# A sparse-attention layer with another threshold search: 256 group maxima as bounds, ten halvings in place of sixteen, and the 256th score picked from the eight largest below the upper bound

**Profiler page.** One profiled execution on the slowest core, in us unless ns is written; L12 is line 12 of the kernel. 1 busy time (PEld: TensorE's weight loads), 2 busy tenths in 40 slices (PEclk: granted clock), 3 DMA queues, 4 the chain that ended last, 5 costly groups with the idle time before them and its releaser, 6 DMA issues.

```text
span 1689.2 us, 26057 instructions; the slowest of 8 cores (1680.6 to 1689.2 us)
## 1 busy us (share of the span) xinstructions
PE 1508.2 (89%) x7128; PEld 643.9 (38%) x7128; DVE 1059.0 (63%) x1668; ACT 957.1 (57%) x1759; POOL 543.8 (32%) x689
## 2 busy tenths in 40 slices
PE   4988888898999989889998999889887899996998
PEld 2433433343434434333343344333323343333343
DVE  3412487758767776887687857988858656642211
ACT  1121356654766876566768875668785957741110
POOL 1133344434523434634234122452203411115110
PEclk9999999999999999999999999999997999998899
DMA  6999957796879777479984786477773596565797
GB/s 119 152 176 174 183 97 116 125 192 115 128 130 154 137 131 153 79 120 174 174 142 82 132 152 124 81 125 116 129 149 83 94 140 112 100 133 115 108 154 150
DMA packets 63067, 221.70 MB, mean 131 GB/s; under 512 B 7120, under 2 KB 7376, under 8 KB 62928
## 3 DMA queue, kind: packets, MB, share of 16 engines
q0 software_dynamic: 53424, 186.34, 69.0%
q1 hardware_dynamic: 9504, 33.70, 6.1%
HBM read 389.55 MB, written 16.78 MB: 241 GB/s over the span
## 4 chain that ended last, share of the span: by engine, by line
PE 42%; ACT 18%; DVE 17%; issue 12%; DMA 8%; POOL 2%; ACTq 1%; DVEq 1%; SPq 0%; POOLq 0%
PE pp L708 9%; PE pp L720 9%; PE pp L736 8%; ACT maskb L1046 8%; PE pp L881 4%; DVE sc L1326 3%; DVE maskb L1360 3%; DMA fw<-ffn_up 3%; ACT R L1037 2%; DMA fw<-ffn_down 2%; PE pp L868 2%; PE pp L903 2%; PE pp L789 2%; ACT sm L1048 2%; DMA xs<-x 2%
## 5 line engine op out<-in xcount | busy, mean ns | idle before, releaser
L708 PE MATMUL pp<-hT,fw 128*128 128x512 bf16 x1408 | 350.2, 385 | 33.8 <-DMA fw<-ffn_up 12.8
L720 PE MATMUL pp<-hT,fw 128*128 128x512 bf16 x1408 | 348.6, 385 | 0.0
L736 PE MATMUL pp<-gT,fw 128*128 128x512 bf16 x1408 | 330.8, 385 | 17.3 <-DMA fw<-ffn_down 11.8
L1451 POOL DMA_DIRECT2D fw<-ffn_up x176 | 98.5, 560 | 477.0 <-PE pp L720 386.7
L1037 ACT ACTIVATE R<-pp,wabs 128x512 f32<-128x512 f32 (+3 forms) x320 | 187.5, 623 | 90.2 <-DVE sc L1326 56.6
L1326 DVE SCALAR_TENSOR_TENSOR sc<-R,wsgn,sc 128x512 f32<-128x512 f32 (+3 forms) x280 | 220.1, 802 | 22.9 <-ACT R L1037 10.0
L1046 ACT ACTIVATE maskb<-sc,sm 128x384 bf16<-128x384 f32 (+13 forms) x154 | 201.4, 1308 | 54.3 <-DVE sm L1366 50.3
L708 PEld LDWEIGHTS pp<-hT,fw 128*128 128x128 bf16 x1408 | 130.9, 98 | 204.7 <-issue 65.8
L736 PEld LDWEIGHTS pp<-gT,fw 128*128 128x128 bf16 x1408 | 133.6, 99 | 189.2 <-issue 45.1
L720 PEld LDWEIGHTS pp<-hT,fw 128*128 128x128 bf16 x1408 | 133.7, 99 | 165.8 <-issue 22.6
L956 ACT ACTIVATE th<-pp 128x512 f32<-128x512 f32 x118 | 70.2, 595 | 171.3 <-PE pp L708 171.0
(11 more groups left out here) (184 smaller groups left out, 2056.3 us busy)
## 6 DMA issues: line engine op xcount, KB each, us to landing
fw<-ffn_up POOLq DMA_DIRECT2D x176, 512.0 KB, 6.7
fw<-ffn_down POOLq DMA_DIRECT2D x88, 512.0 KB, 6.8
mw<-mix_w POOLq DMA_DIRECT2D x46, 512.0 KB, 7.9
mw<-mix_w POOLq DMA_DIRECT2D x56, 384.0 KB, 6.6
xs<-x SPq DMA_DIRECT2D x32, 512.0 KB, 10.3
x<-xs SPq DMA_DIRECT2D x16, 512.0 KB, 8.3
out<-xs SPq DMA_DIRECT2D x16, 512.0 KB, 6.5
mw<-mix_w POOLq DMA_DIRECT2D x4, 400.0 KB, 6.3
```

Source lines behind the costliest of these rows:

```text
L708: mm = e.matmul(bank(b), lhsT=wv[:, c, :], rhs=hT[:, c, :], start=c == 0, stop=c == 7)
L720: mm = e.matmul(bank(b), lhsT=wv[:, c, :], rhs=hT[:, c, :], start=c == 0, stop=c == 7)
L736: mm = e.matmul(bank(b), lhsT=fslot[i % FW_SLOTS][:, q % 16 * 128:q % 16 * 128 + 128], rhs=gT[:, f, :], start=f == 0, stop=f == 21)
L1451: e.dma_start(out=fslot[i % FW_SLOTS], in_=up_d[k][:, 2048 * j:2048 * j + 2048]).then_inc(d_fw[i % FW_SLOTS], 16)
```

**Timings so far.**

| | before |
|---|---|
| time, median of 3 runs (lowest to highest) | 1689.43 us (1689.0 to 1689.71) |
| span of the profiled execution, slowest core | 1689.2 us |
| TensorE (PE) busy | 1508.2 us, 89% |
| VectorE (DVE) busy | 1059.0 us, 63% |
| ScalarE (ACT) busy | 957.1 us, 57% |
| GpSimd (POOL) busy | 543.8 us, 32% |
| longest waits of PE: score matmuls (L835) for ACT R L1037 | 24.0 us in 26 waits |
| PE waits at the first norm (L683), for DVE L1157 | 18.4 us, once |
| PE L708 for the loads of the up weights; L736 for those of the down weights | 12.8 us; 11.8 us |
| first and last start of the mask writes (L1379) | 225.0 us and 1461.8 us |

**Reference program.**

```python
score = jnp.einsum('bqhs,bqh->bqs', jax.nn.relu(dots), wib) * idx_scale   # 8 index heads, 64 wide
score = jnp.where(causal[None], score, -jnp.inf)
_, sel = lax.top_k(score, topk)                                          # topk = 256 keys of each query
ks, vs = gather(k, sel), gather(v, sel)
logits = jnp.einsum('bqhd,bqkd->bqhk', qb, ks) * scale                   # 8 heads, shared keys and values
p = jax.nn.softmax(jnp.where(valid[:, :, None, :], logits, -jnp.inf), axis=-1)
out = jnp.einsum('bqhk,bqkd->bqhd', p, vs)
...
x = x + 0.5 * swiglu(rms_norm(x, ffn1_norm), ffn1_w1, ffn1_w3, ffn1_w2)  # d_model 1024, d_ff 2816
x = x + merged @ w_out                                                   # the mixing step
x = x + 0.5 * swiglu(rms_norm(x, ffn2_norm), ffn2_w1, ffn2_w3, ffn2_w2)
```

**Patch.** The bounds of the search were the smallest causal score and the largest score, each from a pass over the tile. Now one pass takes the maxima of 256 groups (t//2 neighbours each, and the rest folded in with a maximum of two operands). The lower bound is the smallest of these maxima, the upper bound the eighth largest. Ten halvings follow in place of sixteen; the first ten keep their engines, so seven lie on ScalarE and three on VectorE. Then three steps are new. `hi` forms both ends of the interval, and ScalarE takes one more counting pass against the upper end, whose signs it also leaves in `maskb`. `ab` multiplies (score - lower end) by those signs, into a float32 tile. `m8` takes the eight largest of it and picks the one whose rank is still missing. The mask is then written with the picked gap in addition to the lower end, as a two-step comparison. The costs and steps of the scheduler are changed with it. The new tiles `above` and `tops` take 8 KB and 1 KB of each partition, and the SBUF reserved for DMA descriptors is set to 4096 bytes of each partition. The diff leaves out the names of two semaphores.

```diff
@@ -17,7 +17,7 @@
 NT = 16
 NF = 22
 EPS = 1e-6
-NIT = 16
+NIT = 10
 TOPK = 256
 NEG = -1.0e30
 PI = float(np.pi)
@@ -217,9 +217,9 @@
     def search():
         for t in range(NT):
             span = (t + 1) * 128
-            yield [("tile", t)], ("br", t, 0), [("dve", span * 0.00105 + 0.5 if t >= 2 else 0.2)], None
+            yield [("tile", t)], ("br", t, 0), [("dve", span * 0.00105 + 0.9 if t >= 2 else 0.2)], None
             if t >= 2:
-                yield [("br", t, 0)], ("br", t, 1), [("dve", span * 0.00105 + 1.0)], None
+                yield [("br", t, 0)], ("br", t, 1), [("dve", 1.9)], None
             turned = [("mx", t - 1, len(mask_units(t - 1)) - 1)] if t else []
             if t >= 2:
                 for it in range(NIT):
@@ -228,8 +228,12 @@
                         yield need, ("cn", t, it), [("act", span * 0.00083 + 1.1)], None
                     else:
                         yield need, ("cn", t, it), [("dve", span * 0.00104 + 0.8)], None
-            need = [("cn", t, NIT - 1) if t >= 2 else ("br", t, 0)] + turned
-            yield need, ("mk", t), [("dve", span * 0.0006 + 0.5)], None
+            if t >= 2:
+                yield [("cn", t, NIT - 1)], ("hi", t), [("dve", 0.3), ("act", span * 0.00083 + 0.4)], None
+                yield [("hi", t)], ("ab", t), [("dve", span * 0.00104 + 0.4)], None
+                yield [("ab", t)], ("m8", t), [("dve", span * 0.00104 + 1.0)], None
+            need = [("m8", t) if t >= 2 else ("br", t, 0)] + turned
+            yield need, ("mk", t), [("dve", span * 0.0006 + 0.3)], None
 
     def mask_turn():
         for t in range(NT):
@@ -508,7 +512,7 @@
 
 
 def build_nc():
-    nc = bass.Bass("TRN2", target_bir_lowering=False)
+    nc = bass.Bass("TRN2", target_bir_lowering=False, dynamic_dma_scratch_size=4096)
 
     def din(name, shape, dt=F32):
         return nc.dram_tensor(name, list(shape), dt, kind="ExternalInput").ap()
@@ -548,6 +552,8 @@
         ypT = keep("ypT", 2048, BF16).rearrange("p (g t) -> p g t", g=4)
         scb = keep("sc", 4096, F32)
         maskb = keep("maskb", 2048, BF16)
+        above = keep("above", 2048, F32)
+        tops = keep("tops", 256, F32)
         mT = keep("mT", 2048, BF16)
         Eb = keep("E", 2048, BF16)
         Rr = [keep("R%d" % i, 512, F32) for i in range(3)]
@@ -596,10 +602,12 @@
         poolb, pools = cst[:, 24:28], cst[:, 28:32]
         gq, gk = cst[:, 32:96], cst[:, 96:160]
         invf, icnt = cst[:, 160:192], cst[:, 192:208]
-        mhalf, pow2, half_at = cst[:, 208:224], cst[:, 224:241], cst[:, 241:256]
+        mhalf, rank8, pow2, half_at = cst[:, 208:216], cst[:, 216:224], cst[:, 224:241], cst[:, 241:256]
         ssk, rk, ssq, rq, ptmp = sm[:, 0:4], sm[:, 4:8], sm[:, 8:16], sm[:, 16:24], sm[:, 24:40]
         lo, mid, cnt, tmp, rng, cnta, side = (sm[:, 40 + i:41 + i] for i in range(7))
         steps = sm[:, 48:49 + NIT]
+        top8, near8, pick8 = sm[:, 60:68], sm[:, 68:76], sm[:, 76:84]
+        hib, cnth, rank, gapv = (sm[:, 84 + i:85 + i] for i in range(4))
 
         def bank(b, n=512):
             return pp[:, b * 512:b * 512 + n]
@@ -1048,6 +1057,11 @@
                     e.activation(out=side, in_=cnta, func=AF.Sign, scale=-1.0, bias=half_at[:, t - 2:t - 1]).then_inc(a_cnt, 1)
                     e.wait_ge(a_cnt, 2 * acts(t, it) + 2)
                     e.activation(out=mid, in_=side, func=AF.Identity, scale=steps[:, it + 1:it + 2], bias=mid).then_inc(a_mid, 1)
+                elif kind == "hi":
+                    t = step[1]
+                    span = (t + 1) * 128
+                    e.wait_ge(v_hi, t - 1)
+                    e.activation(out=maskb[:, 0:span], in_=sc[t % 2][:, 0:span], func=AF.Sign, scale=-1.0, bias=hib, accum_out=cnth).then_inc(a_side, 1)
                 elif kind == "mx":
                     t, i, b = step[1:]
                     g0, g1 = mask_units(t)[i]
@@ -1334,7 +1348,15 @@
                         c += 1
                         e.wait_ge(v_c, c)
                         if t >= 2:
-                            e.tensor_reduce(out=lo, in_=sc[t % 2][:, 0:span - 128], axis=AX.X, op=ALU.min).then_inc(v_c, 1)
+                            deep = t // 2
+                            rest = span - 256 * deep
+                            if deep > 1:
+                                e.tensor_reduce(out=tops, in_=sc[t % 2][:, 0:256 * deep].rearrange("p (g r) -> p g r", r=deep), axis=AX.X, op=ALU.max).then_inc(v_c, 1)
+                            else:
+                                e.tensor_copy(out=tops, in_=sc[t % 2][:, 0:256]).then_inc(v_c, 1)
+                            c += 1
+                            e.wait_ge(v_c, c)
+                            e.tensor_tensor(out=tops[:, 0:rest], in0=tops[:, 0:rest], in1=sc[t % 2][:, span - rest:span], op=ALU.max).then_inc(v_c, 1)
                             c += 1
                         else:
                             e.memset(lo, -1.0e29).then_inc(v_c, 1)
@@ -1342,10 +1364,11 @@
                         marks["lo"] = c
                     else:
                         e.wait_ge(v_c, marks["lo"])
-                        e.tensor_reduce(out=tmp, in_=sc[t % 2][:, 0:span], axis=AX.X, op=ALU.max).then_inc(v_c, 1)
+                        e.tensor_reduce(out=lo, in_=tops, axis=AX.X, op=ALU.min)
+                        e.max(out=top8, in_=tops).then_inc(v_c, 1)
                         c += 1
                         e.wait_ge(v_c, c)
-                        e.tensor_tensor(out=rng, in0=tmp, in1=lo, op=ALU.subtract).then_inc(v_c, 1)
+                        e.tensor_tensor(out=rng, in0=top8[:, 7:8], in1=lo, op=ALU.subtract).then_inc(v_c, 1)
                         c += 1
                         e.wait_ge(v_c, c)
                         e.tensor_scalar(out=steps, in0=pow2[:, 0:NIT + 1], scalar1=rng, scalar2=None, op0=ALU.mult).then_inc(v_c, 1)
@@ -1364,19 +1387,47 @@
                     c += 1
                     e.wait_ge(v_c, c)
                     e.scalar_tensor_tensor(out=mid, in0=mid, scalar=steps[:, it + 1:it + 2], in1=tmp, op0=ALU.subtract, op1=ALU.add).then_inc(v_mid, 1)
+                elif kind == "hi":
+                    t = step[1]
+                    e.wait_ge(v_mid, dves(t, NIT))
+                    e.wait_ge(a_mid, acts(t, NIT))
+                    e.tensor_tensor(out=hib, in0=mid, in1=steps[:, NIT:NIT + 1], op=ALU.add).then_inc(v_hi, 1)
+                    e.tensor_tensor(out=lo, in0=mid, in1=steps[:, NIT:NIT + 1], op=ALU.subtract).then_inc(v_c, 1)
+                    c += 1
+                    marks["lo"] = c
+                elif kind == "ab":
+                    t = step[1]
+                    span = (t + 1) * 128
+                    e.wait_ge(v_c, marks["lo"])
+                    e.wait_ge(a_side, t - 1)
+                    e.tensor_scalar(out=rank, in0=cnth, scalar1=float(2 * TOPK - span), scalar2=0.5, op0=ALU.add, op1=ALU.mult)
+                    e.scalar_tensor_tensor(out=above[:, 0:span], in0=sc[t % 2][:, 0:span], scalar=lo, in1=maskb[:, 0:span], op0=ALU.subtract, op1=ALU.mult).then_inc(v_c, 1)
+                    c += 1
+                    marks["ab"] = c
+                elif kind == "m8":
+                    t = step[1]
+                    span = (t + 1) * 128
+                    e.wait_ge(v_c, marks["ab"])
+                    e.max(out=near8, in_=above[:, 0:span]).then_inc(v_c, 1)
+                    c += 1
+                    e.wait_ge(v_c, c)
+                    e.scalar_tensor_tensor(out=pick8, in0=rank8, scalar=rank, in1=near8, op0=ALU.is_equal, op1=ALU.mult).then_inc(v_c, 1)
+                    c += 1
+                    e.wait_ge(v_c, c)
+                    e.tensor_reduce(out=gapv, in_=pick8, axis=AX.X, op=ALU.add).then_inc(v_c, 1)
+                    c += 1
+                    marks["gap"] = c
                 elif kind == "mk":
                     t = step[1]
                     span = (t + 1) * 128
-                    if t >= 2:
-                        e.wait_ge(v_mid, dves(t, NIT))
-                        e.wait_ge(a_mid, acts(t, NIT))
-                        e.tensor_tensor(out=lo, in0=mid, in1=steps[:, NIT:NIT + 1], op=ALU.subtract).then_inc(v_c, 1)
-                        c += 1
-                        marks["lo"] = c
-                    e.wait_ge(v_c, marks["lo"])
                     if t:
                         e.wait_ge(p_mx, MASKS_TO[t - 1])
-                    e.tensor_scalar(out=maskb[:, 0:span], in0=sc[t % 2][:, 0:span], scalar1=lo, scalar2=None, op0=ALU.is_ge).then_inc(v_mk, 1)
+                    if t >= 2:
+                        e.wait_ge(v_c, marks["gap"])
+                        e.tensor_scalar(out=maskb[:, 0:span], in0=sc[t % 2][:, 0:span], scalar1=lo, scalar2=gapv, op0=ALU.subtract, op1=ALU.is_ge).then_inc(v_mk, 1)
+                    else:
+                        e.wait_ge(v_c, marks["lo"])
```

(7 more changed lines are left out.)

**Forecast.** TensorE was taken to bound the kernel, 1508.2 us busy of 1689.2 us. Half of 33 us late idle time plus some 6 us for ScalarE's sooner answers made 22 us, hence 1667 us, 8 in 10 between 1645 and 1690 us.

**After the run.** Run time went up by 0.69%.

The changed kernel takes 1702.35 us (median of 12 runs), the kernel before 1690.53 us on the same chips; the ratio is 1.0069 with a 95% interval of 1.0052 to 1.0086. Some 12 us are lost, where 22 us of gain were forecast. In some executions the cores of one die show a lower granted clock and take longer; all ratios here are of the others, so they differ a little from the quotient of the medians.

The account below looks back on a forecast made before the run.

Parts of the forecast that it names:

- TensorE bounds the kernel, and the change can only take back its idle time: Whole kernel: TensorE busy 1508.2 us of the 1689.2 us span; the search uses none, so only TensorE idle time can return.
- The work and the latency of the search: Search of 14 tiles: ScalarE loses some 60 us, VectorE about level; about 11 us less latency a tile, 110 to 150 us.
- Half of 33 us of late idle time comes back: TensorE's late idle time: with an earlier mask, waits can lie under the seventh block; half of 33 us returns.
- two late gaps: TensorE idle 20 us between 1200 and 1300 us, and 13 us between 1500 and 1560 us at chunk 3's merge and norm.
- ScalarE answers score matmuls sooner, 6 us: ScalarE, relieved of search work, answers score and attention matmuls sooner, for some 6 us of gain.
- The way to the other side: Rebuilt order crowds VectorE; new float32 passes delay probability and residual steps: 1697 us; slower in all had chance 0.11.

**Why the prediction was wrong.**

The prediction was 1667 us (1645 to 1690), faster with a chance of 0.81; measured are 1702.35 us, 0.7% slower.

**The main cause: the order of all engines was drawn anew, and worse.** The scheduler orders every engine by estimated costs, and the change alters those. With all the new work but each shared step in its old place, the kernel takes 1684.57 us, 0.9979 times the time before. With the order that came with the change it is 1.0069 times. The order thus costs 1.0069 / 0.9979 = 1.009, some 15 us, and in the old order the new search gives back some 3.5 us (0.21% of 1690). Two runs bear it out from the other sides: the kernel before, with one scheduler cost 0.05 us higher, takes 1729.27 us (ratio 1.0259); the changed kernel with one scheduler cost 0.05 us lower, and so with its order redrawn, takes 1689.86 us (ratio 1.0010). The order here includes a choice that the scheduler makes with it, which of the 176 activations of the feed-forward blocks have a VectorE step more: 58 before, 50 in the changed kernel, 51 in its redrawn order.

**"TensorE bounds the kernel, and the change can only take back its idle time": the first half right, the second failed.** TensorE stays 89% busy with the same 7128 matmuls. But a redrawn order can also add idle time. On core 3, busy and span give 182.4 us idle after (1700.9 - 1518.5) and 171.0 us before (1681.8 - 1510.8), 11 us more; the other 8 us are more busy time for the same matmuls. The mean granted clock of that core fell from 0.969 to 0.964 too; but with the new work in the old order it is 0.964 there as well, at a span of 1677.9 us, so this drop does not explain the loss. The whole difference of 19 us on this core is more than the 12 us of the medians, as cores of a run differ.

**The work and the latency of the search: right about the work, mis-sized in the latency.** Forecast were some 60 us less on ScalarE and VectorE about level; measured are 94 us less (957.1 to 863.2) and 16 us less (1059.0 to 1042.6), of which some 5 us are eight activation steps that the scheduler no longer gives to VectorE (8 x 0.68 us); with the old order kept VectorE is level, at 1060.8 us. Each counting pass costs 1.31 us as before, so 42 fewer are 55 us, which the sum had. The two small ScalarE steps behind each count (0.29 and 0.39 us in the trace of before) it took at some 5 us; 56 halvings fewer make that 38 us. The new passes cost about what was assumed, the length of a VectorE count each: on the largest tile the product takes 2.34 us and the eight largest 2.29 us, where a count with its read-out took 2.37 us. In latency each tile's search was to get some 11 us shorter, 110 to 150 us over 14 tiles. On core 3 the searches sum to 941 us before and 873 us in the changed kernel, 69 us less, and the last one, of tile 15, gets 8 us longer (89.9 to 97.8 us) instead of 11 us shorter. With the old order kept they are 5 us shorter in all (936 us): on engines that take their instructions in a fixed order, the search ends when its neighbours let it. What the changed kernel gains it does not keep either. The mask of tile 11 is written 21 us earlier than before (986.4 and 1007.5 us), but the search of tile 12 starts 17 us later; its first step, before and after:

```profile
1106.28 0.29 DVE L1333 TENSOR_TENSOR sc<-sc,cmask 128x128 f32<-128x128 f32 x1
```

```profile
1122.90 1.78 DVE L1347 TENSOR_TENSOR sc<-sc,cmask 128x128 f32<-128x128 f32 x1
```

By then TensorE has started 4796 matmuls before and 4797 after: it reaches the same point later, and the faster search waits for it. Tile 12 starts later on every core, by 1 to 17 us. The Trainium skill, in PSUM — Partial Sum Buffer, section Engine vs sequencer instructions, calls the queues of ScalarE and VectorE "strict FIFO"; the trace agrees for VectorE: with the new work in the old order it is idle for 2.77 us before a residual add, while a step of the search that is ready stands behind it.

**"Half of 33 us of late idle time comes back": failed.** There were two late gaps. In the first, 1200 to 1300 us, TensorE's idle time on core 3 falls from 20.1 to 16.1 us, which the other stretches more than take away. In the second, near the end, no step is the search's. After the last matmul of the merge of chunk 3 TensorE waits for its norm: the sum of squares, the power on GpSimd, the broadcast back, the scaled input. This wait is there in all three kernels, in windows that begin near the last merge matmul (columns as in the windows above); core 3 before, after, and with the new work in the old order:

```profile
1543.00:1558.00 15.00, 4.84 (x21) 3.79 (x19) 2.39 (x6) 2.94 (x5) 7.24 (x6) 0.66 0.00 0
```

```profile
1566.00:1578.00 12.00, 3.27 (x17) 2.75 (x16) 3.71 (x7) 1.28 (x3) 3.84 (x4) 0.70 0.00 0
```

```profile
1542.00:1556.00 14.00, 4.82 (x19) 3.98 (x20) 4.68 (x8) 1.23 (x2) 4.12 (x4) 0.58 0.00 0
```

TensorE is busy for 3 to 5 of 12 to 15 us in each, at a granted clock of 0.58 to 0.70. The chain in it, after the change (start us, us):

```profile
1566.31 0.70 DVE xs L1473
1567.14 0.64 ACT nsq L953
...
1567.98 1.26 POOL nacc L1535
...
1569.49 1.04 PE pp L692 x8
...
1570.93 1.05 POOL rstd L1542
...
1572.23 2.06 PE pp L702 x8
```

An earlier mask was to move this chain under the seventh block. In the changed kernel the mask of tile 15 did not come early: it starts at 1454.4 us before and at 1456.9 us after. In the changed kernel with the redrawn order it did, at 1446.4 us, and the late waits stayed: from the wait ahead of the merge's last matmuls to the first matmul of the last block TensorE idles for 17.8 us in five waits, where before it was 18.6 us. So a mask that came 8 us earlier did not close the gap; whether a much earlier one would, no run shows.

**"ScalarE answers score matmuls sooner, 6 us": failed in sign.** The wait of the score matmuls for it rose from 26.0 to 35.3 us on core 3. With the new work in the old order it is 25.4 us, and with the old work in a redrawn order 45.8 us. It goes with the order and not with ScalarE's load. It is not the loss, though: the new work in its redrawn order waits 32.2 us for scores and is 12 us faster than the changed kernel.

**The way to the other side was named and under-priced.** The prediction's strongest rival was a rebuilt order that crowds VectorE, at 1697 us, and it held faster at 0.81 all the same. The order was it, but not because new passes are too much for VectorE: the old order and the redrawn one carry the same passes without the loss. That another draw of the order can cost 1% or 2% could not be read from the one trace before, and the range up to 1690 us left no room for it.

**The smaller reserve for DMA descriptors** was not tried alone. It is part of the kernel with the old order and the new work, which is faster than before. The Trainium skill, in SBUF — State Buffer, section SBUF size: 192, 224, or 256?, puts this reserve at 16 KiB per partition, which the change cuts to 4096 bytes; no run here shows the size that it had before. On core 3 the median landing of the up weights goes from 6.5 to 6.7 us and that of the down weights from 6.6 to 7.1 us, and the waits of the feed-forward matmuls for both sum to 14.3 us before, 16.0 us after, and 15.1 us with the new work in the old order. On the slowest core of before they were 24.6 us, so cores differ by more than that.

What stays open: which misplaced steps cost most of the 15 us. A reciprocal of an attention tile that the changed order puts ahead of a feed-forward step is one place, where TensorE stands for 1.9 us. The waits of TensorE for the VectorE steps of the feed-forward (`th`, `gT`) sum to 14.4 us before, 23.0 us in the changed kernel and 17.5 us when its order is redrawn, a difference of 5.5 us where the times differ by 12 us. No run moved single steps.

**What to carry to other kernels.**

Where a list scheduler orders all engines from estimated costs, every change of a step is two changes, the work and the order, and the order can be the larger: here 0.9% against 0.2%. Time the new work once in the old order, and the old work once in a perturbed order, before believing either sign; the second run gives a first idea of how much a single draw can move the time. And time taken out of a chain that is interleaved with others on in-order engines comes back only if the neighbours' places are chosen anew as well.

**What the runs showed that was not expected.**

One estimated cost, higher by 0.05 us for 14 tiles, moved the kernel from 1688 to 1729 us (ratio 1.0259) with the same matmuls and the same search; only two of 176 activations took their other form. The scheduler's own end moved the same way and ranked the four orders as the chip did, as far as the times can be told apart, though at half the size between the extremes. Part of the rest may lie in the clock, for which the scheduler has no term: the granted clock between 600 and 1020 us was 0.97 on core 3 before and 0.95 in the slowest order, and between 1300 and 1500 us 1.00 and 0.92.
